# GpSimd sums the squares of three token blocks in the out-projections, with one ones matmul a block in place of eight

**Profiler page.** How to read it: one execution, slowest core, us unless ns; L and a number is a source line. 1 busy time by engine, 2 the same in 40 slices (tenths; PEclk the granted TensorE clock), 3 DMA queues, 4 the chain that set the end, 5 groups by cost and what they waited for, 6 DMA issues and landing times.

```text
span 942.9 us, 17676 instructions; the slowest of 8 cores (933.3 to 942.9 us)
## 1 busy us (share of the span) xinstructions
PE 809.7 (86%) x5878; PEld 445.0 (47%) x5968; DVE 576.7 (61%) x896; ACT 584.7 (62%) x1030; POOL 196.1 (21%) x226
## 2 busy tenths in 40 slices
PE   1789979998967799989999997999887679998995
PEld 0234444443544466664445444554354446665442
DVE  0499755856489356544757475675558935654476
ACT  2561366765379999993332145666548999998332
POOL 1010000027698300001000000004769820000000
PEclk9999989999978799999999998999997889999998
DMA  8892203120000394009870220220000049300045
GB/s 192 253 136 35 34 1 40 17 40 0 1 2 2 66 230 154 2 2 164 211 145 5 31 34 1 40 34 24 1 1 2 1 97 242 112 1 3 0 179 179
DMA packets 46210, 63.99 MB, mean 68 GB/s; under 512 B 5318, under 2 KB 25338, under 8 KB 46042
## 3 DMA queue, kind: packets, MB, share of 16 engines
q1 hardware_dynamic: 25034, 43.52, 15.3%
q0 software_dynamic: 20224, 18.99, 15.2%
q10 hardware_dynamic: 864, 0.35, 0.2%
HBM read 64.74 MB, written 17.45 MB: 87 GB/s over the span
## 4 chain that ended last, share of the span: by engine, by line
PE 66%; DVE 10%; ACT 10%; issue 9%; POOL 2%; DMA 1%; SPq 1%; DVEq 0%; ACTq 0%; POOLq 0%
PE psa L390 21%; PE psa L757 11%; PE psa L692 8%; PE psa L646 4%; PE psa L712 4%; PE psa L506 4%; ACT xn_sb L880 2%; PE psa L409 2%; PE psa L398 2%; PE psa L675 2%; DVE scr_sb L1068 2%; DVE xn_sb L1227 1%; DMA xT_sb<-xT 1%; PE psa L489 1%; PE psa L680 1%
## 5 line engine op out<-in xcount | busy, mean ns | idle before, releaser
L390 PE MATMUL psa<-xn_sb,ring 128*128 128x512 bf16 (+1 forms) x1087 | 252.3, 388 | 3.7 <-ACT scr_sb L832 1.8
L390 PEld LDWEIGHTS psa<-xn_sb,ring 128*128 128x128 bf16 (+1 forms) x1112 | 110.8, 101 | 136.3 <-issue 18.0
L880 ACT ACTIVATE xn_sb<-psa 128x1024 bf16<-128x1024 f32 (+2 forms) x160 | 138.2, 894 | 6.4 <-PE psa L712 1.6
L786 ACT ACTIVATE xn_sb<-xT_sb 128x512 bf16<-128x512 f32 x96 | 58.7, 627 | 90.1 <-DVE xT_sb L1282 76.7
L1068 DVE SCALAR_TENSOR_TENSOR scr_sb<-scr_sb,vec_sb 128x1024 f32<-128x1024 f32 x72 | 92.1, 1284 | 36.2 <-ACT scr_sb L832 31.2
L1318 POOL DMA_DIRECT2D ring<-w_in x14 | 12.5, 892 | 470.6 <-PE psa L390 277.5
L1282 DVE TENSOR_TENSOR xT_sb<-xT_sb,psa 128x512 f32<-128x512 f32 x64 | 43.8, 685 | 50.0 <-PE psa L757 50.0
L880 ACT ACTIVATE ring<-psa 128x1024 bf16<-128x1024 f32 (+1 forms) x80 | 71.6, 895 | 4.2 <-PE psa L712 1.5
L692 PE MATMUL psa<-xn_sb,scr_sb 128*128 128x512 bf16 (+3 forms) x226 | 63.2, 357 | 6.5 <-ACT xn_sb L880 2.9
L692 PE MATMUL psa<-xn_sb,ring 128*128 128x512 bf16 (+3 forms) x222 | 60.2, 343 | 6.9 <-DVE xn_sb L1227 3.1
L1025 DVE SCALAR_TENSOR_TENSOR xn_sb<-xT_sb,vec_sb,scr_sb 128x512 bf16<-128x512 f32 x64 | 43.8, 746 | 32.1 <-ACT scr_sb L795 32.1
(11 more groups left out here) (185 smaller groups left out, 1508.6 us busy)
## 6 DMA issues: line engine op xcount, KB each, us to landing
xT_sb<-xT SPq DMA_DIRECT2D x64, 256.0 KB, 13.3
x1T<-xT_sb SPq DMA_DIRECT2D x32, 256.0 KB, 8.1
xT_sb<-x1T SPq DMA_DIRECT2D x32, 256.0 KB, 14.0
outT<-xT_sb SPq DMA_DIRECT2D x32, 256.0 KB, 2.7
ring<-w_in POOLq DMA_DIRECT2D x6, 1024.0 KB, 18.1
ring<-w_in POOLq DMA_DIRECT2D x6, 768.0 KB, 8.9
ring<-w_out POOLq DMA_DIRECT2D x2, 1024.0 KB, 20.1
scr_sb<-w_out POOLq DMA_DIRECT2D x4, 512.0 KB, 28.6
```

The source lines that it names most:

```text
L390: ins = pe.matmul(ps[psi][0:m, :], lhsT=W(s, kc, c0, m), rhs=XN(tb, kc), start=kc == 0, stop=kc == 7)
L786: act.activation(out=XN(tb, c), in_=XT(c, tb * 512, 512), func=AF.Square).then_inc(*sq_ok.did(n, tb, c))
L880: act.activation(out=PT(p)[:, 0:w], in_=psa[:, scores_in(p):scores_in(p) + w], func=AF.Exp, scale=scale).then_inc(*p_act.did(l, p))
```

**Starting point.**

| | value |
|---|---|
| time, median of 3 runs | 945.29 us |
| span of the profiled execution, slowest core (core 6) | 942.9 us |
| spans of the 8 cores | 933.3 to 942.9 us |
| TensorE matmuls busy | 809.7 us (86%) |
| VectorE busy | 576.7 us (61%) |
| ScalarE busy | 584.7 us (62%) |
| GpSimd busy | 196.1 us (21%) |
| chain that ended last: PE / DVE / ACT / issue | 66% / 10% / 10% / 9% |
| granted TensorE clock, mean of core 6 | 0.953 |

**Computes.**

```python
D_MODEL, BATCH, SEQ, DEPTH = 1024, 8, 2048, 2

def rmsnorm(x, g, eps=NORM_EPS):
    xf = x.astype(jnp.float32)
    y = xf * lax.rsqrt(jnp.mean(xf * xf, axis=-1, keepdims=True) + eps)
    return (y * g.astype(jnp.float32)).astype(x.dtype)

def hybrid_layer(x, ...):
    h = rmsnorm(x, norm_g)
    proj = jnp.einsum('bsd,dc->bsc', h, w_in)
    ...                                        # convolution, SSD and attention branches
    y = jnp.concatenate([y_a, y_b, y_c], axis=-1)
    return x + jnp.einsum('bsm,md->bsd', y, w_out)

def reference(x, ...):
    for l in range(DEPTH):
        x = hybrid_layer(x, ...)
    return rmsnorm(x, final_norm_g)
```

**Modification.** In both out-projections, for the first three of the four blocks, GpSimd adds the 8 square tiles of a block into one: six adds go to a float32 tile in scratch (NACC), and the seventh writes its sum as bf16 over the first square tile. TensorE then takes one ones matmul on that tile, at the same place in its program. The fourth block's norm, and the norm of the kernel's input, keep their eight matmuls. GpSimd's adds stand behind its weight loads for the next layer, and in the first layer ahead of its last weight load (A1). A hunk that only declares the new semaphore is left out.

```diff
@@ -172,6 +172,7 @@
         RP = {"d": yT[:, 2 * S_LEN:4 * S_LEN].bitcast(F32), "i": yT[:, 4 * S_LEN:6 * S_LEN].bitcast(F32)}
         MC2 = layout(("o", F32, 256), ("ytok", BF16, 16 * 128), off=3 * S_LEN)
         MC2["V"] = layout(("V", BF16, 6 * 396), off=MY["@xd0"])["V"]
+        NACC = layout(("acc", F32, 512), off=10664)["acc"]
         MC2["rec"] = ring[0][:, 3968:3976].bitcast(F32)
         MC2["PT2"] = ring[0][:, 2048:3072]
         D1a = layout(("w", BF16, S_LEN), off=MC2["@ytok"] + 1024)["w"]
@@ -189,6 +190,7 @@
         load_pos = sig("load_pos")
         stored = sig("stored")
         sq_ok, nsum, rstd_ok, xn_ok = sig("sq"), sig("nsum"), sig("rstd"), sig("xn")
+        sq_sum = sig("sq_summed")
         pA, a_act, a_dve = sig("projA"), sig("gateA"), sig("convA")
         dt_mm, dt_act, dt_dve, cs_mm = sig("dt_mm"), sig("dt_act"), sig("dt_dve"), sig("cs_mm")
         cv_mm, cv_act, cv_dve, cv_out = sig("conv_mm"), sig("conv_evac"), sig("conv_taps"), sig("conv_silu")
@@ -393,6 +395,10 @@
             def norm(n, tb):
                 if tb >= 1:
                     on.wait_ge(*rstd_ok.at(n, tb - 1, "ln"))
+                if n >= 1 and tb < 3:
+                    on.wait_ge(*sq_sum.at(n, tb))
+                    pe.matmul(ps[7][:, :], lhsT=ones_b, rhs=XN(tb, 0), start=True, stop=True).then_inc(*nsum.did(n, tb))
+                    return
                 for c in range(8):
                     on.wait_ge(*sq_ok.at(n, tb, c))
                     ins = pe.matmul(ps[7][:, :], lhsT=ones_b, rhs=XN(tb, c), start=c == 0, stop=c == 7)
@@ -1318,6 +1324,17 @@
                 pool.dma_start(out=ring[s][:, :].rearrange("p (kc n) -> p kc n", kc=8)[:, :, 0:ncols],
                                in_=src.rearrange("(kc k) n -> k kc n", k=128)).then_inc(*load_ring[s].dma(*tag))
 
+            def sum_squares(n, tb):
+
+                for c in range(1, 8):
+                    on.wait_ge(*sq_ok.at(n, tb, c))
+                    if c >= 2:
+                        on.wait_ge(*sq_sum.at(n, tb, c - 1))
+                    elif tb >= 1:
+                        on.wait_ge(*sq_sum.at(n, tb - 1))
+                    pool.tensor_tensor(out=XN(tb, 0) if c == 7 else NACC, in0=XN(tb, 0) if c == 1 else NACC, in1=XN(tb, c),
+                                       op=ALU.add).then_inc(*(sq_sum.did(n, tb, c) if c < 7 else sq_sum.did(n, tb)))
+
             def small(l):
                 pool.dma_start(out=wqb[:, :].rearrange("p (kc n) -> p kc n", kc=2),
                                in_=wqb_d[l].rearrange("(kc k) n -> k kc n", k=128)).then_inc(*load_small.dma(l))
@@ -1424,6 +1441,9 @@
                     ring_load(A0, win_d[l + 1][:, 0:512], 512, l + 1, "A", 0)
                     small(l + 1)
                     ring_load(X0, win_d[l + 1][:, 1024:1536], 512, l + 1, "X0")
+                for tb in range(3):
+                    sum_squares(l + 1, tb)
+                if l + 1 < L:
                     on.wait_ge(*o_mm.at(l, 27))
                     ring_load(A1, win_d[l + 1][:, 512:1024], 512, l + 1, "A", 1)
```

More of the change, by code:

```diff
@@ L210, in build @@
         sigs = [load_c, load_cb, load_posf, *[s for r in load_x for s in r], *load_ring, load_small, load_wdt, load_d1, load_pos, stored,
-                sq_ok, nsum, rstd_ok, xn_ok, pA, a_act, a_dve, dt_mm, dt_act, dt_dve, cs_mm, cv_mm, cv_act, cv_dve, cv_out,
+                sq_ok, sq_sum, nsum, rstd_ok, xn_ok, pA, a_act, a_dve, dt_mm, dt_act, dt_dve, cs_mm, cv_mm, cv_act, cv_dve, cv_out,
                 tr0_mm, xs_ok, bk_ok, z_mm, z_act, rows_st, rows_ok, load_ck, xd_ok, t_ok, dm_mm, cb_mm, ssd_mm, dl_ok, gn_act, y_turn, yb_ok, g_ok, yv_ok, mt_ok,
```

**Estimate beforehand.** The prediction took TensorE's gapless chain of matmuls to bound both out-projections; 945.3 less 9.1 us for 42 ones matmuls, with nothing expected back, gave 936.2 us. It forecast 936.4 us, with a range of 933.5 to 941.5 us.

**Outcome.** Change in run time: -1.2%.

The changed kernel takes 934.37 us (median of 6 runs) against 945.41 us before (6 runs). The ratio is 0.9878 with a 95% interval of 0.9859 to 0.9897, that is 11.5 us less (9.7 to 13.3 us). One execution before (981.7 us) and two after (977.39 and 1017.01 us) were of a slow kind, in which the cores of one die have a lower granted clock, and the ratio leaves them out. The profiled execution of the changed kernel took 934.83 us, with a span of 933.3 us on its slowest core (core 2).

The account below looks back on a forecast made before the run.

Parts of the forecast that it names:

- 42 x 0.216 = 9.1 us off the path: Both out-projections: seven ones matmuls fewer in each of three blocks in two layers, 0.216 us each, all on TensorE's path.
- the last block's norm and the tail: Last block and the tail behind it: as before, and should only start earlier.
- a GpSimd add at 1.1 to 1.4 us: GpSimd's 512-column add, estimated by proportion from a 384-wide one; at most 1.5 us with 0.13 us between dependent adds.
- 5.4 us of slack: Block's last square ends at 440.6 us, its sum is wanted at 446.0; the last add takes about 1.5.
- a square to come every 1.73 us: Squares arrive once a tile, every 1.73 us (8 x 0.216), so GpSimd keeps up.
- a third of their time free: Vector adds have a third of their time free, so sharing the memory with GpSimd was expected to cost nothing.
- the vector adds may be stretched: VectorE's adds may lengthen while GpSimd shares the memory with them; nothing expected back.
- GpSimd falls behind only from about 2 us an add: A block takes 13.8 us for seven adds, so only adds of about 2 us or more fall behind.
- the slower outcome that it named: GpSimd add of about 2.7 us: TensorE waits some 12 us a layer, 960 us; slower by over 0.3%: chance 0.07.
- The sum, 936.2 us: Whole kernel: 945.3 - 9.1 = 936.2 us, with nothing expected back from the added GpSimd work.

**Why the prediction was right.**

The measured outcome's main cause is that TensorE, which bounds both out-projections, no longer runs 42 ones matmuls of 0.216 us, 21 in each: the stretch from the first to the last projection matmul fell from 60.4 to 55.9 us in both, 9.0 us together. With those matmuls taken away and GpSimd's adds left out, the stretches were again 55.9 us and the kernel took 0.9874 of the time before, like the change (0.9878). With the adds made and the matmuls kept they were 60.4 and 60.5 us, and the kernel took 0.9993.

Point by point:

- The prediction took 42 x 0.216 = 9.1 us off the path. The chain of waits had 1.73 us for a block's eight ones matmuls and has 0.22 us for the one; 9.0 us came off the two stretches. Right. The Trainium skill, in "TensorE: Matmul & The Clock Gate", section "Wait — 56ns, not 53.3ns?", has about 215.7 ns from start to start for 512 columns at the full clock; these chains, at a granted clock of 1.00, agree with 13.81 us for 64 matmuls.
- It expected the last block's norm and the tail to be only earlier. The tail is 13.6 us after 13.5. Right.
- It put a GpSimd add at 1.1 to 1.4 us and at most 1.5 with the gap. With VectorE quiet an add takes 1.16 us, and 1.30 us from start to start. Beside VectorE's scaling it takes 1.60 to 1.72 us, so the mean of the 30 middle adds is 1.345 us. The bound was too low for the adds that overlap the scaling.
- It gave 5.4 us of slack against 1.5 for the last add, some 3.9 left, read from the first block, whose own tiles have no scaling beside them, and it took a square to come every 1.73 us throughout. The first block had 4.0 us left, but the second had 2.1 (ready at 460.27, wanted at 462.36). Beside the scaling a square came only every 1.92 us before the change, so the second block's last square ended 4.8 us ahead of its first ones matmul, where the first block's ended 5.4 ahead; with GpSimd's adds one comes every 2.23 us, which leaves 4.0 us, and the last add takes 1.72. It held that VectorE and ScalarE have a third of their time free; during the scaling VectorE has none. The mechanism was named ("the vector adds may be stretched") but given to the wrong operation: the scaling is stretched (a pair took 1.41 us before and 1.71 beside the adds), and the residual adds, with one input in PSUM, are not (685 and 683 ns).
- It said that GpSimd falls behind only from about 2 us an add. With every add made twice, 2.6 to 3.1 us a tile, TensorE waited for the sums and each out-projection took 17 to 18 us longer than with the change. So the slower outcome that it named was real in kind, and was avoided by GpSimd's speed. Its size was not derived: 57 us of adds against 49 us of projection is 8 us of waiting a layer, not 12. No run has an add between 1.72 and 2.6 us a tile, so the limit of 2 us is not tested.
- The sum, 936.2 us (936.4 was forecast), lies 2 us above the measured 934.37, and the gain of 11.5 us has an interval from 9.7 that leaves out 9.0. The sum put every stage but the out-projections at no change. The slowest cores of the two profiled executions differ by 9.6 us in span: 8.7 came off the two out-projections, 2.5 off the second layer's body (383.8 and 381.3 us) and 0.5 off the tail, while the first projection began 2.1 us later. The mean span over all cores of the executions that the ratio compares was 929.0 us, beside 939.8 us in five executions of the kernel before. These are 10.8 us, so the part beyond 9.0 is more than the luck of one slowest core. The adds are not needed for it: with the matmuls taken away and no adds the mean was 928.4 us. With the adds alone it was 938.2, 1.6 us less than before, though the slowest core's time hardly changed (0.9993).
- That part goes with the granted clock in stages whose own instructions are unchanged. In the second layer's body, the cores with a clock of 0.83 in the 20 us that begin 80 us behind the first out-projection took 383.5 to 385.5 us, and those with 0.91 took 380.6 to 382.8. One core of eight had 0.83 with the change and one with the matmuls taken away and no adds, three before and five with the adds alone. In the stage ahead of the first out-projection, the median was 376.1 us before and 372.4 after, but 372.7 with the adds alone, where the kernel's time was as before; that stage also ends ahead of the first matmul that the change takes away. What makes the clock fall in one place or another is open.

**What to carry to other kernels.**

A sum over tiles ahead of a ones matmul can move to an idle engine, and each ones matmul so saved is worth its full time where TensorE's chain has no gaps. Check that the engine that adds keeps up with the tiles, and price its operations beside the ones it will overlap, not only alone: here the slack of the later blocks was about half that of the first. The full time of the matmuls that leave the chain gives the size. A difference in a stage that the change doesn't touch is to be read core by core, with the granted clock, before it is credited to the change.

**What the runs showed of the hardware.**

GpSimd and VectorE slow one another by operation. GpSimd's 128x512 add went from 1.16 to 1.72 us beside VectorE's scaling, whose two inputs are in SBUF. A pair of scalings went from 1.41 to 1.71 us beside the adds, and to 2.60 us in the kernel that makes every GpSimd add twice. VectorE's add with one input in PSUM stayed at 682 to 685 ns on the average in all kernels. The Trainium skill, "GPSIMD Engine Reference", section "1. Specifications", names contention with VectorE instructions "with two SBUF inputs", and the trace agrees. In "SBUF — State Buffer", section "Who interferes with whom", the Trainium skill calls the port pair that the two engines share "an exclusive lock". Here the instructions overlap in part: two adds (2 x 1.16 us) and a pair of scalings (1.41 us) would take 3.7 us in turn, and the kernel with the doubled adds ran such a round, with a residual add beside it, in 3.1 us. How long within an instruction the ports are held, no run shows.

The granted clock in a stage with unchanged instructions differed from core to core and between executions, and the stage with it: core 6 had 0.91 from 70 to 90 us and 0.84 from 110 to 130 us in a stage of 376.4 us, and 1.00 and 0.91 there in one of 372.3 us.
